# Expert layers of a two-block network in f32: from the third expert on, the gathered tokens are turned by VectorE in 32x32 squares instead of by TensorE, and ScalarE scales and shifts them in place

**Trace summary.** One profiled execution on the slowest core, in us unless ns is written; L12 is line 12 of the kernel. 1 busy time (PEld: TensorE's weight loads), 2 busy tenths in 40 slices (PEclk: granted clock), 3 DMA queues, 4 the chain that ended last, 5 costly groups with the idle time before them and its releaser, 6 DMA issues. The chain is left out here.

```text
span 4061.9 us, 41680 instructions
## 1 busy us (share of the span) xinstructions
PE 3778.4 (93%) x16116; PEld 1723.8 (42%) x16116; DVE 2656.0 (65%) x3557; ACT 901.9 (22%) x1736; POOL 546.1 (13%) x415
## 2 busy tenths in 40 slices
PE   6989995999997998996999999799988999999998
PEld 3444442333333444443333333344476444444443
DVE  6779737888885588966688888445443253333676
ACT  2244321111111234421211111233243110000000
POOL 2000002121111000001111110000020022222541
PEclk8999997999998999998999999899998999999999
DMA  8210327999995631055799998311010111111454
GB/s 300 82 42 1 123 80 286 350 348 348 351 347 181 228 103 42 1 194 211 277 350 357 342 355 329 104 36 37 16 45 17 75 46 52 42 42 42 176 202 166
DMA packets 186964, 682.50 MB, mean 168 GB/s; under 512 B 16656, under 2 KB 80784, under 8 KB 137616
## 3 DMA queue, kind: packets, MB, share of 16 engines
q1 hardware_dynamic: 177264, 646.27, 42.4%
q0 software_dynamic: 9504, 33.56, 3.4%
HBM read 637.83 MB, written 41.94 MB: 167 GB/s over the span
## 5 line engine op out<-in xcount | busy, mean ns | idle before, releaser
L1724 PE MATMUL ps<-w_raw,h_act 128*64 128x512 f32 x2048 | 456.0, 598 | 6.2 <-ACT h_act L1829 6.2
L1777 PE MATMUL ps<-w_down,h_act 128*128 128x512 f32 x960 | 417.2, 592 | 0.6 <-DVE h_act L1945 0.6
L1724 PE MATMUL ps<-w_t,h_act 128*64 128x512 f32 x1536 | 342.0, 594 | 0.0
L3437 PE MATMUL ps<-h_act,arena_two 128*128 128x512 f32 x704 | 313.2, 592 | 1.8 <-ACT h_act L455 0.9
L983 DVE SCALAR_TENSOR_TENSOR y<-y,par_one 128x1024 f32<-128x1024 f32 x240 | 307.2, 1280 | 2.6
L1724 PEld LDWEIGHTS ps<-w_raw,h_act 128*64 128x64 f32 x2048 | 148.7, 138 | 300.1 <-issue 300.1
L1777 PEld LDWEIGHTS ps<-w_down,h_act 128*128 128x128 f32 x960 | 180.1, 190 | 217.6 <-issue 215.2
L3437 PE MATMUL ps<-arena_two 128*128 128x512 f32 x528 | 237.4, 592 | 0.0
L1945 DVE STREAM_TRANSPOSE h_act<-h_act 32x256 f32<-32x256 f32 x512 | 223.2, 436 | 20.6
L2279 PE MATMUL ps<-h_act,arena_two 128*128 128x512 f32 x544 | 235.4, 593 | 1.0 <-DVE h_act L466 1.0
L650 PE MATMUL ps<-h_act,arena_a 128*128 128x512 f32 x512 | 221.6, 593 | 4.5 <-DVE h_act L466 2.0
(11 more groups left out here) (487 smaller groups left out, 5830.8 us busy)
## 6 DMA issues: line engine op xcount, KB each, us to landing
w_raw<-in_w_gate SPq DMA_DIRECT2D x128, 1024.0 KB, 7.4
w_raw<-in_w_up SPq DMA_DIRECT2D x128, 1024.0 KB, 9.9
w_down<-in_w_down SPq DMA_DIRECT2D x128, 1024.0 KB, 8.2
arena_two<-in_ffn_w_down SPq DMA_DIRECT2D x44, 1024.0 KB, 4.9
arena_two<-in_ffn_w_up SPq DMA_DIRECT2D x22, 1024.0 KB, 5.1
arena_b<-in_w_ada SPq DMA_DIRECT2D x32, 512.0 KB, 5.3
arena_b<-in_w_ada_T SPq DMA_DIRECT2D x32, 512.0 KB, 4.4
arena_two<-in_w_in SPq DMA_DIRECT2D x21, 512.0 KB, 3.9
```

The costliest lines, as they stand in the source:

```text
L1724: last = nc.tensor.matmul(out[w * TOK:(w + 1) * TOK, :], left[:, k, :], right[:, w, k, :], start=begins and k == 0, stop=k == KH1 - 1, ski ...
L1777: last = nc.tensor.matmul(ps[:, 4 + i, :], hidT[:, k * P:(k + 1) * P], down[:, c, k % 2, i * HALF:(i + 1) * HALF], start=(k == 0), stop=(k ...
L3437: last = nc.tensor.matmul(ps[:, q % 8, :], left[:, k, :], right[k], start=k == 0, stop=k == KH - 1)
```

**Starting point.**

| | before |
|---|---|
| time, median of 3 runs (lowest to highest) | 4063.68 us (4060.52 to 4064.96) |
| time of the profiled execution | 4063.72 us |
| its span in the profile | 4061.9 us |
| mean granted TensorE clock | 0.971 |
| TensorE busy | 3778.4 us (93%) |
| VectorE busy | 2656.0 us (65%) |
| ScalarE busy | 901.9 us (22%) |
| GpSimd busy | 546.1 us (13%) |
| 750.0 to 905.8 us, four experts of layer 0: TensorE / VectorE / ScalarE busy | 155.80 / 128.87 / 28.64 of 155.80 us |
| the same stretch: granted clock, share of DMA engines | 1.00, 0.93 |

**Task.**

```python
h2 = rms_norm(x, norm2_g[l]) * (1.0 + scale2) + shift2
x = x + gate2 * expert_choice_ffn(h2, w_router[l], w_gate[l], w_up[l], w_down[l])

def expert_choice_ffn(h, w_router, w_gate, w_up, w_down):
    cap = CAPACITY_FACTOR * S // N_EXPERTS                      # 128
    aff = jax.nn.softmax(jnp.einsum('bsd,de->bse', h, w_router), axis=-1)
    gate, idx = lax.top_k(aff.transpose(0, 2, 1), cap)
    xe = jax.vmap(lambda hb, ib: hb[ib])(h, idx)                # 128 tokens x 1024 for each expert
    hid = jax.nn.silu(jnp.einsum('becd,edf->becf', xe, w_gate)) * jnp.einsum('becd,edf->becf', xe, w_up)
    ye = jnp.einsum('becf,efd->becd', hid, w_down) * gate[..., None]
    return jax.vmap(lambda ib, yb: jnp.zeros((S, D)).at[ib.reshape(-1)].add(yb.reshape(-1, D)))(idx, ye)
```

**Modification.** For experts 0 and 1 of each layer nothing changes. For experts 2 to 15 VectorE turns the gathered tokens with 16 operations of 32x256 from `xe` straight into `xeT`, and ScalarE applies scale and shift to `xeT` in place. TensorE's eight transposes of each of these experts are gone. In VectorE's order the turn of expert e+2 stands after the third differences of expert e+1 and ahead of the eviction of the down product of expert e. The gather into an `xe` buffer now waits for the squares.

```diff
                 for e in range(N_EXP):
                     if e + 4 < N_EXP:
-                        pool.wait_ge(xe_turned, e + 3)
+                        pool.wait_ge(xe_squares, 16 * (e + 1))
                         gather(e + 4)
...
                     if e < final:
                         m1(e + 1)
                         m2(e + 1)
-                    if e + 2 < N_EXP:
-                        turn_tokens(e + 2)
                     if e < final:
                         down_product(e)
...
                 def keep_tokens(e):
-                    act.wait_ge(xe_turned, e + 1)
-                    if e >= 2:
-                        act.wait_ge(m4_done, e - 1)
+                    if e < 2:
+                        act.wait_ge(xe_turned, e + 1)
+                    else:
+                        act.wait_ge(xe_squares, 16 * (e - 1))
                     for k in range(KD):
-                        nc.scalar.activation(xeT[e % 2][:, k, :], ps[:, 6 + k // 4, (k % 4) * P:(k % 4 + 1) * P],
+                        made = ps[:, 6 + k // 4, (k % 4) * P:(k % 4 + 1) * P] if e < 2 else xeT[e % 2][:, k, :]
+                        nc.scalar.activation(xeT[e % 2][:, k, :], made,
                                              ACT.Identity, bias=core.mod[:, shift_at + k:shift_at + k + 1],
                                              scale=core.gain[:, k:k + 1]).then_inc(xeT_kept, 1)
...
+                def turn_tokens(e):
+                    xe_k = xe[e % 2].rearrange("p (k n) -> p k n", k=KD)
+                    dve.wait_ge(gathered[e % 2], 16 * (e // 2 + 1))
+                    dve.wait_ge(m4_done, e - 1)
+                    for q in range(4):
+                        for j in range(4):
+                            nc.vector.transpose(xeT[e % 2][j * SQUARE:(j + 1) * SQUARE, :, q * SQUARE:(q + 1) * SQUARE],
+                                                xe_k[q * SQUARE:(q + 1) * SQUARE, :, j * SQUARE:(j + 1) * SQUARE]).then_inc(xe_squares, 1)
...
                     for w in range(2):
                         third_difference(e + 1, w)
+                    if e + 2 < N_EXP:
+                        turn_tokens(e + 2)
                     dve.wait_ge(down_used, PER * (e + 1))
```

More of the change, by code:

```diff
@@ L1583, in experts @@
     first_half, second = slice(0, HALF), slice(HALF, 2 * HALF)
-    (xe0, xe1, xe_turned, xeT_kept, hidT_kept,
+    (xe0, xe1, xe_turned, xe_squares, xeT_kept, hidT_kept,
      m1_done, m2_done, m6_done, m5_done, m7_done, m3_done, m4_done, down_used,
@@ L1589, in experts @@
      ye_kept, scattered, last_made, eights, indexed, replaced, placed, lists_turned, lists_kept, turned_back, chosen) = together.take(
-        "xe0", "xe1", "xe_turned", "xeT_kept", "hidT_kept",
+        "xe0", "xe1", "xe_turned", "xe_squares", "xeT_kept", "hidT_kept",
         "m1_done", "m2_done", "m6_done", "m5_done", "m7_done", "m3_done", "m4_done", "down_used",
```

**Estimate beforehand.** TensorE was taken as the bound before the change and VectorE after it. Each expert's period grows by 6.8 us to 45.7 us; 28 x 6.8 = 190 us gives 4254 us, range 4205 to 4285 us.

**Outcome.** Run time went up by 6.2%.

| | before | after |
|---|---|---|
| time, median | 4063.15 us (4 runs) | 4312.74 us (4310.28 to 4317.12, 4 runs) |
| ratio, with its 95% interval | | 1.0616 (1.0598 to 1.0634) |
| span in the profile | 4061.9 us | 4315.3 us |
| mean granted TensorE clock | 0.971 | 0.948 |
| TensorE busy | 93% | 89% |

A forecast was written before the change was run, and what follows sets the result against it.

The forecast's parts named there:

- TensorE was the bound, and the 1.09 us of its transposes would be lost in idle time: Expert layers: TensorE busy throughout 155.80 us of four experts; 7 us of idle time before m7 swallow the 1.09 us saved.
- Sixteen squares would take 7.4 us on VectorE, more than it had to spare: VectorE, each expert: eight squares took 3.70 us, so 16 take 7.4 us against 2.33 us of waits; VectorE becomes the bound.
- the milder case: keep_u2 is not held up, only VectorE's load counts: 7.4 us less some 3.6 us, 28 x 3.8 = 106 us, 4170 us.
- The scaling would wait for the squares and hold up keep_u2 and m7: ScalarE: squares end at 913.7, scaling at 916.6, then keep_u2; m7 starts near 917.4 against 910.6.
- The operation that adds m7 to m5 would follow m7's start by 3.65 us, as before: VectorE: the addition of m7 to m5 comes 3.65 us after m7's start, at 921.05.
- From that operation to the next squares VectorE's chain would keep its 30.93 us: VectorE: from adding m7 to m5 until the next squares 30.93 us, so these start at 952.0; period 45.7 us.

**Why the kernel became slower, and where the prediction was wrong.**

The main cause is an order on ScalarE that became harmful through the squares, the 16 operations by which VectorE now turns the tokens of an expert. keep_u2 is a copy of 0.6 us that the product m7 waits for; it stands behind ScalarE's scaling of the next expert's tokens, and that scaling now waits for the squares. TensorE stands idle for 7.13 us ahead of m7 in each of 28 experts (14 in each of two layers), and its clock falls meanwhile. With keep_u2 moved ahead of the scaling the kernel took 4172.9 instead of 4312.7 us: 140 of the 250 us. The rest is VectorE's load. In the steady state an expert took 38.94 us before and takes 47.77 us now. Taken away one after the other, the parts are:

| part | us for each of 28 experts | shown by |
|---|---|---|
| VectorE's load: 7.44 us of squares, less the waits that they fill | 4.0 | with keep_u2 moved ahead of the scaling the kernel took 4172.9 us, 112 us more than the kernel before |
| m7 starts late, behind keep_u2 | 3.0 | the rest of the 140 us by which that move makes the changed kernel faster, less the next part: (140 - 57) / 28 |
| TensorE's clock, which falls while m7 waits | 2.05 | with 6.3 us of unused products in the idle time the kernel took 4255.4 instead of 4312.7 us |

They add up to 252 us against the 249.6 us measured, since the kernel before took 4060.5 us beside the run with the move and 4063.15 us beside the changed kernel. The second part is a remainder, and the parts are not independent: with the scaling held back in the kernel before, without any squares, the delay alone cost 200 us, and 200 + 112 is more than the 250 us of both together.

Point by point:

- **TensorE was the bound, and the 1.09 us of its transposes would be lost in idle time.** This held. TensorE was busy for all of four experts before and now stands idle for 7.13 us in each, so the transposes taken away buy nothing.
- **Sixteen squares would take 7.4 us on VectorE, more than it had to spare.** This held: they took 7.44 us. VectorE had two waits for TensorE, of 2.33 and 1.29 us, to set against them, and 7.44 - 2.33 - 1.29 = 3.8 us is what the period grew by (42.73 against 38.94 us) once keep_u2 stood ahead of the scaling. The prediction named this as the milder case, with 106 us more; the kernel with that order took 112 us more.
- **The scaling would wait for the squares and hold up keep_u2 and m7.** This held: m7 was forecast 11.15 us after the squares began and came 11.19 us after. That it met so closely is in part luck: the scaling took 3.19 us and not the 2.9 us of the trace before, and some 0.2 us had been added ahead of m7 without a row. Delaying only the scaling, until VectorE's fourth differences were made, with the transposes still on TensorE and no squares at all, cost 200 us (4260.2 against 4060.5 us). So a late scaling in this order does harm by itself, and not only where VectorE is full.
- **The operation that adds m7 to m5 would follow m7's start by 3.65 us, as before.** This is the step that failed. It took over a duration of 3.65 us from a trace in which TensorE never stood idle, into a kernel in which the forecast itself had TensorE idle for 7 us just ahead of m7. The granted clock falls to 0.5 (the 1.2 GHz level) in the last 2.9 us of that idle time and is still 0.50 in the first 3.9 us of m7; the operation came 919.35 - 913.70 = 5.65 us after m7's start. That is 2.0 us for each expert, 28 x 2.0 = 56 us, and 4254 + 56 = 4310 us against 4312.7 us measured. With the idle time filled with products that nobody uses, the clock was 1.00 there and in the first 3.8 us of m7, the 5.65 us became 3.70 us, and m7 with the product behind it took 7.09 us in each of the 28 experts. The time was 4255.4 us, against the 4254 us that had been forecast without the clock.
- **From that operation to the next squares VectorE's chain would keep its 30.93 us.** This held: 950.28 - 919.35 = 30.93 us.

The Trainium skill, page "TensorE: Matmul & The Clock Gate", section "What's actually happening", says of the clock that "the default state is throttled, and activity releases the throttle", with levels of 1.2 and 2.4 GHz. The trace agrees: the granted clock was 1.00 in the first 4.0 us of the idle time, 0.52 in its last 2.9 us, 0.50 in the first 3.9 us of m7 and 1.00 again in what followed. The forecast had an idle stretch of this length ahead of m7 and priced m7's start at the upper level.

The Trainium skill, page "VectorE: DVE Perf Modes", section "Rules for kernel authors", advises TensorE for a transpose of 128x128 where a result in PSUM is acceptable. This case agrees for gathered tokens of 128x1024: eight transposes took 1.09 us on TensorE, and sixteen operations of squares took 7.44 us on VectorE, while ScalarE's pass over them took 2.90 us from PSUM and 3.19 us in place.

What is not settled: no kernel had both keep_u2 ahead of the scaling and a filled idle time. In the kernel with that move alone the clock still fell in about every second expert, yet the period was 42.73 us whether it fell or not.

**What to carry to other kernels.**

When work moves to an engine that has idle time (VectorE was busy for 128.87 of 155.80 us in the steady state), do not ask only whether it fits, but who stands behind it in program order on every engine: here a copy of 0.6 us that had nothing to do with the tokens was queued behind them, and an order that cost nothing while its input came early (keep_u2 waited 9.33 us for TensorE anyway) became 140 of the 250 us. And where a forecast makes TensorE wait, price what it runs next at both levels of the clock: after 7.13 us of idle time all of 28 experts ran slowly at first, and the durations of a trace without idle time did not hold there.

**What the runs showed of the hardware beyond that.**

Similar idle times do not end in the same clock. With keep_u2 ahead of the scaling TensorE waited 2.70 us ahead of one m4 and 2.87 us ahead of the next; the first m4 then took 3.65 us and the second 5.35 us. The table by stretches for the two m4:

```profile
938.40:941.90 3.50, 3.48 (x17) 1.20 (x18) 1.98 (x3) 1.25 (x2) 0.00 (x0) 1.00 1.03 267
...
981.20:986.30 5.10, 5.10 (x16) 1.55 (x18) 3.45 (x7) 1.18 (x2) 0.00 (x0) 0.67 1.01 279
```

The granted clock was 1.00 in the first and 0.67 in the second. The length of the wait does not decide it here: in the same run one m4 took 5.35 us after a wait of only 2.37 us. From the third of these experts of each layer on, m4 took 5.35 and 3.65 us in turn, one expert and the next. In the kernel before with only the scaling delayed, m7 with m3 also alternated, between some 9.8 and 8.7 us, after waits of 4.7 us. After the 7.13 us of the changed kernel nothing alternates. A single expert's trace would therefore mislead; the price of an idle time is to be read over several. What makes them alternate is not shown.
